# Residual rows added on TensorE, last sums read by two engines, one more place for weights, last unit in quarters

## What was changed

A fifteenth place for weights, `ring_m`, lies in the memory of `mix` and the squares; it holds units 7 and 17 and waits for the squares to be summed at its first load. The rows of the mixed values and of `w_out` are renumbered for it (A, C, B), and `bias_s` moves. During four late groups, TensorE adds `x_tok` to the down sums by an identity product each. The last down sums are therefore only copied out of PSUM: quarters 0 and 2 by ScalarE, 1 and 3 by VectorE. The last unit is loaded, split and multiplied by quarters, the last but one loaded by halves. In the last group, `silu`, `gate_full`, `gate_upper` and `gate_lower` take other places between the splits. The second norm is cut in two steps, one unit later, and ScalarE runs a small SiLU behind its root.

```diff
+    r_mix = sb.cut(UNIT + 4 * NT)
+    ring_m, low_m = both(Region(r_mix.start, r_mix.end - r_mix.start), "ring_m", 1)
...
-        i = min(range(len(raw_places)), key=lambda place: (free_after[place], place))
+        i = PLACE_M if n in (RAW + 2, IN_UNITS.index(("cv", 3))) else min(range(PLACE_M), key=lambda place: (free_after[place], place))
...
-    after(DVE_AFTER, U_FFN + 2, "norm2", 0)
-    after(ACT_AFTER, U_FFN + 2, "root2", 0)
+    after(DVE_AFTER, U_FFN + 2, "mean2", 0)
+    after(ACT_AFTER, U_FFN + 3, "root2", 0)
+    after(DVE_AFTER, U_FFN + 3, "norm2", 0)
...
-        after(ACT_AFTER, n + 4 - last, "silu", g)
-        after(DVE_AFTER, n + 4 - last, "gate_full", g)
-        after(ACT_AFTER, n + 5 - last, "gate_upper", g)
-        after(DVE_AFTER, n + 5 - last, "gate_lower", g)
+        if g < NG - 1:
+            after(ACT_AFTER, n + 4, "silu", g)
+            after(DVE_AFTER, n + 4, "gate_full", g)
+            after(ACT_AFTER, n + 5, "gate_upper", g)
+            after(DVE_AFTER, n + 5, "gate_lower", g)
+
+    ACT_MID = {UNITS - 2: "gate_upper"}
+    DVE_MID = {UNITS - 3: "gate_full"}
+    after(ACT_AFTER, UNITS - 3, "silu", NG - 1)
+    after(DVE_AFTER, UNITS - 3, "gate_lower", NG - 1)
...
+            if u >= UNITS - 2:
+                size = COLS if u == UNITS - 1 else HALF
+                for i in range(UNIT // size):
+                    sp.dma_start(raw(u)[:, i * size:(i + 1) * size], io["units"][u, :, i * size:(i + 1) * size])\
+                        .then_inc((quarter_in if u == UNITS - 1 else late_half_in)[i], 16)
+                return
...
+            if place_of[u] == PLACE_M and load_no[u] == 1:
+                sp.wait_ge(s("sq_total"), 1)
...
+        def add_rows(m):
+
+            pe.matmul(ps[0:NT, 4 + m, :], ident[0:NT, 0:NT], x_tok[:, m * COLS:(m + 1) * COLS], start=False, stop=False,
+                      skip_group_check=True)
...
+            if NG - 2 - NC4 <= g < NG - 2:
+                add_rows(g - (NG - 2 - NC4))
...
+        def last_down():
+
+            n = UNITS - 1
+            for m in range(NC4):
+                upper, lower = (part[:, m % 2 * COLS:(m % 2 + 1) * COLS] for part in split_at(n, m // 2))
+                pe.wait_ge(s("w_hi"), split_no(n, 0) + m)
+                for part in (gate_hi, gate_lo):
+                    pe.matmul(ps[0:NT, 4 + m, :], part[:, (NG - 1) % 2, GJ - 1, :], upper, start=False, stop=False, skip_group_check=True)
+                pe.wait_ge(s("w_lo"), split_no(n, 0) + m)
+                pe.matmul(ps[0:NT, 4 + m, :], gate_hi[:, (NG - 1) % 2, GJ - 1, :], lower, start=False, stop=True,
+                          skip_group_check=True).then_inc(s("half_used"), 1)
...
+            nc.scalar.activation(sq_junk[:, 0:1], small[:, 0:1], ACT.Silu)
...
-            act.wait_ge(s("y_made"), m + 1)
+            if m % 2 == 0:
+                act.wait_ge(s("half_used"), half_no(UNITS - 1, 0) + m + 1)
+                nc.scalar.activation(x_tok[:, m * COLS:(m + 1) * COLS], ps[0:NT, 4 + m, :], ACT.Copy).then_inc(s("y_read"), 1)
+                act.wait_ge(s("y_read"), m // 2 + 1)
+            else:
+                act.wait_ge(s("y_made"), m // 2 + 1)
...
-        for m in range(NC4):
-
-            dve.wait_ge(s("half_used"), half_no(UNITS - 1, m // 2) + 1)
-            cols = x_tok[:, m * COLS:(m + 1) * COLS]
-            tt(cols, cols, ps[0:NT, 4 + m, :], ADD).then_inc(s("y_made"), 1)
+        for m in (1, 3):
+            dve.wait_ge(s("half_used"), half_no(UNITS - 1, 0) + m + 1)
+            copy(x_tok[:, m * COLS:(m + 1) * COLS], ps[0:NT, 4 + m, :]).then_inc(s("y_made"), 1)
```

More of the change, by code:

```diff
@@ L75 @@
 UNITS = U_FFN + NG * U_GRP
-OUT_ORDER = [(g, 3) for g in range(4)] + [(g, q) for g in range(4) for q in (1, 2)] + [(g, 0) for g in range(4)]
+OUT_ORDER = [(g, 1) for g in range(4)] + [(g, q) for g in range(4) for q in (3, 2)] + [(g, 0) for g in range(4)]
 RAW, RAW_E, RAW_H = 5, 4, 3
@@ L167, in hybrid_layer @@
     sums = sb.take("sums", [P, 2, NS])
-    r_mix = sb.cut(2 * KC * NT)
+    r_mix = sb.cut(UNIT + 4 * NT)
+    ring_m, low_m = both(Region(r_mix.start, r_mix.end - r_mix.start), "ring_m", 1)
     sq_2 = Region(r_mix.start, r_mix.end - r_mix.start).take("sq_2", [P, 4, XW])
+    mix_lo = r_mix.take("mix_lo", [P, KC, NT], F32R)
+    r_mix.cut(UNIT + 4 * NT - 2 * KC * NT)
     mix = r_mix.take("mix", [P, KC, NT])
-    mix_lo = r_mix.take("mix_lo", [P, KC, NT], F32R)
     r_z = sb.cut(6 * XW + 2 * NT + 8 + 2 * NS + 8 * NT + 4 * NS + 8 * NT + 32)
@@ L226, in hybrid_layer @@
     ch_sq = r_x.take("ch_sq", [P, 4, NT])
+    bias_s = Region(r_x.at, r_x.end - r_x.at).take("bias_s", [8, 2, P])
     ch_rs = r_x.take("ch_rs", [P, 4, NT])
@@ L251, in hybrid_layer @@
     q_sq = r_av.take("q_sq", [NT, 8, 64])
-    r_lo = Region(r_mix.end - KC * NT * 4, KC * NT * 4)
-    bias_s = r_lo.take("bias_s", [8, 2, P])
     r_wg = Region(r_gate.start, r_gate.end - r_gate.start)
@@ L317, in hybrid_layer @@
     raw_places = [(t[:, i, :], low[:, i, :]) for t, low, n in ((ring, low_ring, RAW), (ring_e, low_e, RAW_E), (ring_h, low_h, RAW_H),
-                                                              (ring_x, low_x, 1), (ring_o, low_o, 1)) for i in range(n)]
+                                                              (ring_x, low_x, 1), (ring_o, low_o, 1), (ring_m, low_m, 1)) for i in range(n)]
     hi_places = [w_hi[:, i, :] for i in range(SPLITS)]
     EARLY_DONE, SIDE_DONE, GATES_DONE, OWN_DONE = done(IN_UNITS.index(("cv", 3))), half_no(22, 0), half_no(3, 0) + 1, half_no(U_OUT, 0)
+    PLACE_M = len(raw_places) - 1
     unit_in = [s(f"unit_in{i}") for i in range(len(raw_places))]
     PARTS = [(0, COLS), (COLS, HALF), (HALF, UNIT)]
-    first_in_part = [[s(f"first_part{n}{part}") for part in range(3)] for n in range(2)]
-    free_after = [0] * RAW + [EARLY_DONE] * RAW_E + [SIDE_DONE] * RAW_H + [GATES_DONE, OWN_DONE]
+    piece_in = [s(f"piece{i}") for i in range(6)]
+    first_in_part = [piece_in[3 * n:3 * n + 3] for n in range(2)]
+    quarter_in, late_half_in = piece_in[0:4], piece_in[4:6]
+    free_after = [0] * RAW + [EARLY_DONE] * RAW_E + [SIDE_DONE] * RAW_H + [GATES_DONE, OWN_DONE, 0]
     place_of, load_no, load_after = [], [], []
     for n in range(UNITS):
-        i = min(range(len(raw_places)), key=lambda place: (free_after[place], place))
+        i = PLACE_M if n in (RAW + 2, IN_UNITS.index(("cv", 3))) else min(range(PLACE_M), key=lambda place: (free_after[place], place))
         place_of.append(i)
@@ L338, in landed @@
     def landed(n, half):
+        if n == UNITS - 2:
+            return late_half_in[half], 32
         return unit_in[place_of[n]], 16 * load_no[n]
@@ L450, in hybrid_layer @@
         after(DVE_AFTER, n + 3, "h2_lower", g)
-    after(DVE_AFTER, U_FFN + 2, "norm2", 0)
-    after(ACT_AFTER, U_FFN + 2, "root2", 0)
+    after(DVE_AFTER, U_FFN + 2, "mean2", 0)
+    after(ACT_AFTER, U_FFN + 3, "root2", 0)
+    after(DVE_AFTER, U_FFN + 3, "norm2", 0)
     for g in range(NG):
         n = U_FFN + unit_of("up", g, 3) + (1 if 0 < g < NG - 1 else 0)
-        last = 1 if g == NG - 1 else 0
         after(ACT_AFTER, n + 1, "z_out", g)
@@ L850, in _ @@
                 pe.wait_ge(s("au_gelu"), 1)
-            pe.wait_ge(s("mix_lo"), (3, 1, 1, 2)[q])
+            pe.wait_ge(s("mix_lo"), (3, 2, 1, 1)[q])
             out = ps[0:NT, OUT_BANK[g], :]
             split_unit(U_OUT + i, q == 0, lambda k, part: (mix_hi, mix_lo)[part][:, k, :],
-                       [(out, KQ * q + k, q == 3 and k == 0) for k in range(KQ)])
+                       [(out, KQ * q + k, q == 1 and k == 0) for k in range(KQ)])
             for name in PE_STEPS.get((U_OUT + i, 1), ()):
@@ L903, in _ @@
         down(NG - 3, 1)
-        for g in (NG - 2, NG - 1):
-            for i in range(GJ):
-                down(g, i)
+        def last_down():
[8 more added lines that the diff above has]
+                          skip_group_check=True).then_inc(s("half_used"), 1)
+        down(NG - 2, 0)
+        down(NG - 2, 1)
+        down(NG - 1, 0)
+        last_down()
     @block.scalar
@@ L920, in hi_half, with hi_quarter @@
             nc.scalar.activation(split_at(n, half)[0], raw(n)[:, half * HALF:(half + 1) * HALF], ACT.Copy).then_inc(s("w_hi"), 1)
+        def hi_quarter(q):
+            n, at = UNITS - 1, slice(q * COLS, (q + 1) * COLS)
+            act.wait_ge(quarter_in[q], 32)
+            act.wait_ge(s("half_used"), half_no(n, q // 2) - SPLITS + 1)
+            nc.scalar.activation(split_at(n, q // 2)[0][:, q % 2 * COLS:(q % 2 + 1) * COLS], raw(n)[:, at], ACT.Copy).then_inc(s("w_hi"), 1)
         def hi_first(u, part):
@@ L926, in hi_first @@
             nc.scalar.activation(upper[:, a % HALF:a % HALF + b - a], raw(u)[:, a:b], ACT.Copy).then_inc(s("first_hi"), 1)
-        def hi(n):
-            hi_half(n, 0)
-            hi_half(n, 1)
         def squares(q):
@@ L1095, in step @@
             if name == "mix_c":
-                upper_mixed("mix_c", slice(12, 16))
```

(61 more changed lines are left out.)

## The program it belongs to

```python
z = rmsnorm(x, norm1) @ w_in                  # columns for three mixers A, B, C
a_out = gelu(au) * (tril(w_s) @ rmsnorm(gelu(av)) + b_s)
b_out = sliding_window_attention(bq, bk, bv)  # window 128, 16 query heads, 2 kv heads
c_out = rmsnorm(mlstm(cq, ck, cv, ci, cf)) * sigmoid(co)
x = x + concat(a_out, b_out, c_out) @ w_out
z = rmsnorm(x, norm2) @ w_up                  # 2 x 5632 columns: g and a
g, a = split(causal_conv3(z, conv_state) + conv_b)
y = x + (silu(g) * a) @ w_down                # also returned: keys, values, states, conv rows
```

## Baseline

| | |
|---|---|
| median of 3 runs | 645.53 us |
| profiled execution | 645.34 us, span 643.9 us (slowest core) |
| spans of the 8 cores | 636.3 to 643.9 us |
| TensorE busy | 613.2 us (95%) |
| VectorE busy | 561.3 us (87%) |
| ScalarE busy | 485.9 us (75%) |
| DMA moved | 196.15 MB, mean 305 GB/s |
| chain that ended last | TensorE 74%, DMA 13%, SyncE's queue 4% |

### Its profile

How to read it: one execution, slowest core, us unless ns; L and a number is a source line. 1 busy time by engine, 2 the same in 40 slices (tenths; PEclk the granted TensorE clock), 3 DMA queues, 4 the chain that set the end, 5 groups by cost and what they waited for, 6 DMA issues and landing times.

```text
span 643.9 us, 11033 instructions; the slowest of 8 cores (636.3 to 643.9 us)
## 1 busy us (share of the span) xinstructions
PE 613.2 (95%) x3157; PEld 417.1 (65%) x3157; DVE 561.3 (87%) x820; ACT 485.9 (75%) x697; POOL 23.4 (4%) x52
## 2 busy tenths in 40 slices
PE   2999999999999999889999999999999999999996
PEld 2997989689966666446666666666666666555553
DVE  2888887968898979799999999999999998888896
ACT  4962674647489867798888888888888888777873
POOL 0000000000000000000000000000000000010010
PEclk9999998999999999899999999999999999999998
DMA  8982684739999999999999999999999999999982
GB/s 200 348 288 97 233 262 154 235 135 313 334 344 346 325 340 338 345 364 333 342 346 345 340 330 337 349 345 337 341 333 341 348 340 345 332 345 341 344 296 75
DMA packets 28756, 196.15 MB, mean 305 GB/s; under 512 B 3501, under 2 KB 3765, under 8 KB 5589
## 3 DMA queue, kind: packets, MB, share of 16 engines
q1 hardware_dynamic: 27156, 191.81, 87.5%
q10 hardware_dynamic: 1543, 3.65, 1.8%
HBM read 194.14 MB, written 1.30 MB: 304 GB/s over the span
## 4 chain that ended last, share of the span: by engine, by line
PE 74%; DMA 13%; SPq 4%; DVE 3%; ACT 3%; issue 2%; DVEq 0%; POOL 0%; ACTq 0%; POOLq 0%
PE ps L574 35%; PE ps L578 18%; DMA ring_o<-units 6%; DMA ring_e<-units 5%; PE ps L552 4%; SPq L476 3%; PE ps L549 3%; PE ps L559 2%; PE ps L520 2%; DMA x<-x 2%; PE ps L557 1%; ACT w_hi L920 1%; PE ps L522 1%; PE ps L526 1%; DVE low_ring L1225 1%
## 5 line engine op out<-in xcount | busy, mean ns | idle before, releaser
L1225 DVE TENSOR_TENSOR low_ring<-ring,w_hi 128x1024 fp32r<-128x1024 f32 x148 | 174.5, 1218 | 13.9 <-ACT w_hi L920 13.3
L920 ACT ACTIVATE w_hi<-ring 128x1024 fp32r<-128x1024 f32 x148 | 149.6, 1050 | 37.7 <-PE ps L559 19.3
L574 PE MATMUL ps<-w_hi,h_hi 128*70 128x512 f32 x352 | 139.3, 396 | 2.3 <-ACT w_hi L920 2.3
L574 PE MATMUL ps<-w_hi,h_lo 128*70 128x512 f32 x352 | 138.9, 395 | 0.0
L1225 DVE TENSOR_TENSOR low_ring_e<-ring_e,w_hi 128x1024 fp32r<-128x1024 f32 x90 | 105.8, 1220 | 10.4 <-ACT w_hi L920 10.2
L920 ACT ACTIVATE w_hi<-ring_e 128x1024 fp32r<-128x1024 f32 x90 | 90.6, 1050 | 13.2 <-PE ps L578 5.1
L1225 DVE TENSOR_TENSOR low_ring_h<-ring_h,w_hi 128x1024 fp32r<-128x1024 f32 x66 | 77.6, 1219 | 5.9 <-ACT w_hi L920 5.8
L574 PE MATMUL ps<-w_hi,gate_hi 128*70 128x512 f32 x176 | 70.8, 402 | 4.5 <-DVE gate_lo L1610 2.3
L574 PEld LDWEIGHTS ps<-w_hi,h_hi 128*70 128x70 f32 x352 | 49.3, 140 | 34.7 <-issue 3.3
L574 PEld LDWEIGHTS ps<-w_hi,h_lo 128*70 128x70 f32 x352 | 49.3, 140 | 32.2 <-issue 0.6
L574 PE MATMUL ps<-w_hi,gate_lo 128*70 128x512 f32 x176 | 69.7, 396 | 0.0
(11 more groups left out here) (322 smaller groups left out, 1026.8 us busy)
## 6 DMA issues: line engine op xcount, KB each, us to landing
ring<-units SPq DMA_DIRECT2D x74, 1024.0 KB, 16.9
ring_e<-units SPq DMA_DIRECT2D x45, 1024.0 KB, 18.7
ring_h<-units SPq DMA_DIRECT2D x33, 1024.0 KB, 21.1
ring_x<-units SPq DMA_DIRECT2D x14, 1024.0 KB, 16.6
ring_o<-units SPq DMA_DIRECT2D x10, 1024.0 KB, 22.0
x<-x SPq DMA_DIRECT2D x3, 1032.0 KB, 14.3
param<-param ACTq DMA_DIRECT2D x1, 1187.0 KB, 11.0
x<-x SPq DMA_DIRECT2D x2, 516.0 KB, 8.1
```

The costliest lines, as they stand in the source:

```text
L574: pe.matmul(to, tokens(k, part), upper[:, i * cols:(i + 1) * cols], start=(start and part == 0), stop=False, skip_group_check=True)
L920: nc.scalar.activation(split_at(n, half)[0], raw(n)[:, half * HALF:(half + 1) * HALF], ACT.Copy).then_inc(s("w_hi"), 1)
L1225: tt(lower, raw(n)[:, half * HALF:(half + 1) * HALF], upper.bitcast(F32), SUB).then_inc(s("w_lo"), 1)
```

## Measured

The kernel now needs 0.67% less time.

The changed kernel took 640.16 us (median of 5 runs, 639.79 to 642.37). Its ratio to the kernel before is 0.9933, 95% interval 0.9914 to 0.9952: 4.3 us off 645.53 us, within 3.1 to 5.6 us. (The medians differ by 5.4 us. The profiled execution took 639.79 us.

The account below looks back on a forecast made before the run. Weight loads were taken to set the pace from 544 to 624 us, then a tail of about 17 us by ScalarE, VectorE and TensorE; 2 + 2.7 + 0.7 = 5.4 us off 645.5, so 640.0 us, range 636.8 to 643.8.

Parts of the forecast that it names:

- The order: In the tail, SiLU moved behind the next unit's upper half: the wait shifts to VectorE's lower part, saving 2.7 us.
- The sums: At the very end, four last sums take 2.67 us on one engine; only one quarter's read remains, saving 0.7 us.
- The identity products: In the starved groups, four products at an estimated 0.48 us take 1.9 us of TensorE time, from 4.6 us of slack.
- The lead: Saturated load stream starts up to one unit ahead through the new place: at most 3.1 us, counted 2 us after products.
- The second norm's steps and the small SiLU: SiLU table load and norm reordering act in a stretch where DMA is saturated: counted as nothing.
- the strongest way to the other side: Stream runs dry after 144 us, losing the lead; products and quarters burden the tail, clock falls: about 647 us; no separate chance.

## Looking back

### Why the prediction was right in its total, and which of its terms were off

The main cause of the gain is the new order of the last group's gate steps, with the SiLU behind the next unit's upper half instead of ahead of it. With that order alone the old kernel's end, from the last copy of up sums to the end of the core, fell from 24.6 to 22.1 us in the mean of the cores; with that order alone taken back, the changed kernel's end grew from 21.6 to 24.0 us. That is 2.4 us of a gain of 4.3 us (interval 3.1 to 5.6). In whole time the order was worth 3.2 us taken back (0.9983 of the kernel before instead of 0.9933) and 1.8 us added alone (0.9972).

The prediction summed 2 us for an earlier load stream, 2.7 us for the order and 0.7 us for the sums to 5.4 us off 645.5 us, which is 640.1 us and not the 640.0 us that it states. The medians differ by just 5.4 us, but that is luck: the ratio says 4.3 us, each of the three terms came out smaller, and one that was counted as nothing seems to have brought some. Term by term:

- **The order, 2.7 us: right in mechanism, 2.4 us in size.** It was forecast that ScalarE's 2.07 us of waiting for the convolution's taps would go, that TensorE's 2.17 us wait behind it would shift to the next unit's lower part, which VectorE makes, and that most of the stretch at a low clock would go. Measured: waits of 0.18 us and 0.60 us, and a clock of 1.00 instead of 0.74. The clock is part of the price. Before, five cores needed 20.7 to 21.1 us from the last up sums to TensorE's end, and three 19.5 us. These windows of the kernel before (length, busy us of TensorE and of its weight loads, VectorE, ScalarE, GpSimd, then clock, DMA share, GB/s) are core 0, one of the three, and cores 3 and 5, two of the five:

```profile
621.00:628.00 7.00, 5.04 (x22) 2.65 (x21) 5.84 (x10) 6.13 (x8) 0.00 (x0) 1.00 0.35 138
```

```profile
622.50:629.50 7.00, 4.91 (x16) 2.74 (x15) 5.84 (x10) 6.05 (x8) 0.00 (x0) 0.76 0.38 146
```

```profile
624.80:631.80 7.00, 5.03 (x16) 2.57 (x15) 5.80 (x10) 5.97 (x8) 0.00 (x0) 0.80 0.29 114
```

  Within each window TensorE had waited 1.75 us on core 0, 2.09 us on core 3 and again 1.75 us on core 5. With the new order all cores are at 17.5 to 18.2 us: about 1.6 us come from the wait where the clock stayed up, and 3 us where it fell as well. The low stretch is the level of 1.2 GHz: on the slowest core before, from 630.38 to 631.66 us, the granted clock is 0.50 and the products start 0.42 to 0.43 us apart (630.38, 630.80, 631.23); at the full 2.4 GHz they start 0.23 us apart. The Trainium skill, "TensorE: Matmul & The Clock Gate", section "Wait — 56ns, not 53.3ns?", gives 426.7 ns between 512-column products at the low clock and 215.7 ns at the high one; the first agrees with this trace, whose second is some 0.015 us longer.

- **The sums, 0.7 us: 0.5 us, by the quarters and hardly by the second engine.** The prediction held the four sums' 2.67 us on one engine against a single quarter's read left behind the last product. From TensorE's end to the span's end it was 4.2 us before, 3.7 us after, and 3.8 us with one engine adding all four quarters and without the identity products. With the new order alone it was still 4.2 us. So the quarters bring it, by exclusion, and the second engine some 0.1 us. ScalarE could not start its second read until 1.32 us after the end of its first, since the store of VectorE's quarter, and with it the wait for that quarter, comes first in its program.

- **The identity products, 1.9 us of TensorE time: mis-sized, and without a measurable effect.** They were priced by a row of plain float32 products of 280 columns, 8 records in 2.1 us. These records were taken for 8 products, but the program issues 4 there, with two records each. One of the four identity products of the changed kernel (first line), on its slowest core:

```profile
536.66 1.02 PE L920 MATMUL ps<-x_tok,first 70*70 70x512 f32 x2
537.12 0.79 PE L597 MATMUL ps<-w_hi,h_hi 128*70 128x512 f32 x1
537.75 0.40 PE L597 MATMUL ps<-w_hi,h_lo 128*70 128x512 f32 x1
```

  From 536.66 to 537.75 there is one such product and one of 0.23 us, so it takes an estimated 0.86 us, and four take 3.4 us instead of 1.9 us. The Trainium skill, "FP8 and Floating Point Precision", section "TensorE Precision Notes", counts four passes for true FP32; the trace roughly agrees (0.86 us beside 4 x 0.23 = 0.92 us). Yet without them the kernel took 0.9937 of the time before, and with them 0.9933 and 0.9929: they lie in TensorE's wait for loads. On one chip TensorE was busy for 76.8 of the 80 us from 544 us with them (and the old order) and for 74.2 us without them, in the mean of the cores, and the last copy of up sums came no earlier without them (618.8 beside 618.4 us). That they eat part of the lead is not borne out; the lead was smaller for another reason.

- **The lead, 2 us net of the products: smaller, 0.7 to 1.4 us for the place.** The prediction let the fifteenth place put the stream of loads one unit ahead. The extra unit is there at 144 us: 33.0 MB moved instead of 31.9 MB in the mean of the cores, the 1 MB that was counted as 3.1 us. But by 200 us the difference is 0.5 MB, and by 256 us 0.4 MB. With the place alone taken away it is 0.8 to 0.9 MB at 144 us and only 0.1 to 0.2 MB at 256 us, against two kernels with the place on the same chip. Core 2 shows the loss, before and then after (the last figure is GB/s):

```profile
0.00:144.00 144.00, 130.44 (x884) 115.09 (x885) 113.10 (x189) 84.72 (x127) 2.37 (x8) 0.99 0.70 218
144.00:200.00 56.00, 55.68 (x360) 44.23 (x360) 50.41 (x88) 39.55 (x77) 0.58 (x1) 1.00 0.98 324
```

```profile
0.00:144.00 144.00, 129.54 (x891) 113.84 (x892) 114.28 (x190) 84.79 (x127) 2.95 (x8) 1.00 0.70 226
144.00:200.00 56.00, 55.64 (x360) 43.68 (x359) 50.07 (x88) 40.63 (x80) 0.00 (x0) 1.00 0.96 316
```

  Ahead by 8 x 144 = 1,150 KB at 144 us, the core gives back 8 x 56 = 450 KB by 200 us. The place is not used again after unit 17, so the number of places from then on is that of before, and a stream that is a unit ahead runs out of free ones. The place is what does it: between 160 and 176 us the DMA share is 0.84 to 0.95 on every core in all five profiled executions of kernels with the place, and 0.97 to 1.01 in the three of kernels without it. The prediction had named a stream that runs dry after 144 us and loses the lead as the strongest way to the other side; the lead is lost by over half, and the rest of that rival (the products in the critical end, the clock still falling) did not happen. With the place alone taken away the kernel took 0.9955 of the time before, 1.4 us behind the changed kernel, with overlapping intervals; the last up sums came 0.7 and 1.1 us later than in the two kernels with the place on the same chip (one without the identity products, one with the old order). That the place is worth something is likely, but not settled.

- **The second norm's steps and the small SiLU, counted as nothing since DMA is saturated there: close.** They do bring the first copy of up sums 2.6 us forward (260.8 instead of 263.4 us). Of these, 1.8 us are still there, unchanged, from 294 to 513 us, so there it is TensorE that sets the pace; behind that it waits for loads, and 1.3 us are left at the last copy. Undone, the kernel took 0.9938 of the time before beside 0.9929 with them on the same chip: 0.6 us, which is less than the intervals. The norm and the small SiLU were not tried apart.

The sum from the runs is 2.4 (order) + 0.5 (quarters) + 0.7 to 1.4 (place) + 0.6 (norm) = 4.2 to 4.9 us, which agrees with the 4.3 us measured; but the last two terms are within the noise of their runs. In the pair of traces before and after, the last up sums are only 0.5 us earlier, where these two terms would give 1.3 to 2.0 us. Why they fall short there is open.

### What to carry to other kernels

A wait for a slow step that stands in an engine's program ahead of work that is already possible is passed on to the engine behind it: here a 2.07 us wait of ScalarE became up to 2.17 us on TensorE, and the way out of it gained 1.6 us, or 3 us where TensorE had also dropped to its lower clock. So read the order of the programs in the last stage first, where no later load can take the time up. Where loads set the pace, as here, time gained early was kept only as far as there were free places to load ahead into; one more place, used early only, moved one unit forward, and most of it was given back when the others were full. Count the products, not the records, when a row of the profile is taken for a price.

### What the runs showed that was not expected

In the kernel before, the clock stayed at 1.00 after a wait of 1.75 us on two cores and fell after the same 1.75 us on a third, in the same execution and at the same place of the program; it also fell after 2.09 us on a fourth. So the length of this wait alone does not tell whether the clock falls, and the same order cost the cores 1.6 or 3 us. The cores of one execution reach the last up sums up to 6.4 us apart (612.7 to 619.1 us before), more than the whole gain, and the slowest core changes from run to run: a single core's trace would have shown 5.7 us here, the means of the cores 3.5 us (640.3 to 636.8 us).
